# State-space loop, first six steps: the sum of the two turned halves made by output products in PSUM in place of GpSimd's addition

## The chip, the cores and the metric

One core of one Trainium2 chip runs the whole program. The metric is device time in microseconds (us) for one execution; the time before is 1960.57 us, the median of three runs (1959.24, 1960.57 and 1961.91). Five engines work side by side, each through its own instruction stream in order, and meet through semaphores: TensorE (PE, matmuls; its weight loads are listed as PEld), VectorE (DVE), ScalarE (ACT), GpSimd (POOL) and SyncE (SP, which here only issues DMA). TensorE writes its results to PSUM; GpSimd works on SBUF here.

## The reference, cut to what matters

The program is a two-layer encoder over 256 frames of 2048 channels. The change lies in the mixer of the second layer, a state-space model of 128 groups with 16 channels and 64 complex states each:

```
lam_bar = exp(lam * step)
b_bar   = (lam_bar - 1) / lam * b
bu      = einsum('blgh,gph->blgp', u, b_bar)          # complex
h_t     = lam_bar * h_(t-1) + bu_t                    # associative scan over 256 frames
y       = Re(einsum('blgp,ghp->blgh', h, c)) + d * u
g       = gelu(y) @ w_glu ;  x = x + val * sigmoid(gate)
```

So per group: a product into the states, a complex linear recurrence over time, a product out of the states of which the real part is kept, and a direct term. All inputs and outputs are float32.

## The kernel before, in words

Before this stage lies the first layer with its MLP; after it the gated product with `w_glu` (in the code GLU) and the second MLP. All large products split float32 operands into a high and a low part and take three products.

The state-space stage runs in 16 steps (`KC`, counter `c`), each for 128 channels, which are 8 groups in four pairs (`TPC`, index `t`). The two groups of a pair sit on the two halves of the 128 partitions (index `g`), so each small matmul uses 64 rows and 64 columns of the array. Time is cut into 64 blocks of 4 frames. The complex recurrence is made real by a turn: the block inputs `v` (real and imaginary, index `k`) are multiplied by cosines and sines, the two products are combined so that the recurrence has a real factor only, VectorE scans it, and the result is turned back, again with cosines and sines.

Step `c` goes through the engines like this:

- PE `s5_in(c)` (line 1142): 16 products, slot weights times `us`, into the bank of `v`. A slot holds the step's weights and cosines (six slots, loaded by SP ahead of use).
- DVE `s5_rotate(c)` (lines 2241, 2242): `ab` = `v` times cosine, and `v` times sine.
- POOL `s5_turned(c)` (line 2760): `zb`, the two halves of `ab` combined.
- DVE `s5_scan(c)` (lines 2250, 2255, 2256): the scan into the bank `g`, then `pp[..., 0]` = `g` times cosine and `pp[..., 1]` = `g` times sine. The second raises `s5_p`. These three and the two of the rotation make five VectorE operations a step.
- POOL `s5_unturned(c)` (line 2766): `pp[..., 0]` becomes `pp[..., 0]` plus `pp[..., 1]` with `k` exchanged. It raises `s5_sum`.
- PE `s5_out(c)` (lines 1155, 1160): for each `t` two direct products (`direct` times `us`) and four products of the slot's output weights with `pp[..., 0]`, one for each `k` and `g`, accumulated in the bank of `y`. It raises `s5_y`.
- ACT `s5_gelu(c)` (line 1661): gelu of `y`; SP stores it and loads it back in another layout (`yt`); ACT `s5_high` (line 1666) and POOL `s5_low` (line 2772) split that into the operand `A2` of the GLU product and raise `a2_ready`.

A float32 product appears in the trace as two matmuls and two weight loads.

The order on each engine is written out by hand. In TensorE's loop the order of iteration `c` is `s5_in(c + 1)`, `s5_out(c - 2)` and, from `c` = 7, one piece of the GLU product (`glu_piece`, lines 1181 to 1183), six long matmuls at a time. VectorE's iteration is `s5_rotate(c + 1)`, `s5_scan(c)`, with one weight split (line 1829) before `c` = 12. GpSimd's is `s5_turned(c)`, `s5_unturned(c - 1)`, the scaling of later inputs `us` (line 2753) and, from `c` = 5, `s5_low(c - 5)`. After the loop SP issues the remaining GLU weight loads (line 683), behind the last load of `yt` (line 690).

Waits that matter: `s5_scan(c)` waits for `zb` of its step, for the decay factors that ACT writes (line 1652), and before it writes `pp` for `s5_out(c - 2)`; `s5_rotate(c)` waits for `s5_in(c)`; `glu_piece(0)` waits for the low parts of the first two steps.

Of the kernel before, what the change touches and what calls it, by code (L numbers as in the profile page):

```python
# [41 lines left out]
HD = 64  # L42
# [13 lines left out]
NC4 = L // CT  # L56
# [29 lines left out]
NP2 = 32 + NH  # L86
V_ALONE = 13
INPUTS_AHEAD = 3


P_Q = 0
# [64 lines left out]
def trunk_kernel(nc, x, mix_norm_e, w_in_e, conv_w, conv_b, lru_wa, lru_ba, lru_wx, lru_bx, lru_lambda,  # L156
# [4 lines left out]
    with ctx:  # L161
        def sb(name, shape, dt=F32, on=ctx):
            return on.enter_context(nc.sbuf_tensor(name, shape, dt))

        def sem(name):
            return ctx.enter_context(nc.semaphore(name))
# [39 lines left out]
        with ExitStack() as o:  # L206
# [3 lines left out]
            pp = sb("pp", [P, 2, 2, TPC, 2, NC4 + 1], on=o)  # L210
# [167 lines left out]
        s5_p = sem("s5_p")  # L378
        s5_sum = sem("s5_sum")
# [58 lines left out]
        def y_bank():  # L438

            return px[:, 2, 0:L].rearrange("p (t n) -> p t n", t=TPC)  # L440
# [11 lines left out]
        def slot_of(c):  # L452

            n = c % NSLOT
            return slot[:, n, :] if n < 4 else slot_last[:, :] if n == 4 else slot_over_sums[:, :]
# [12 lines left out]
        def out_unit(u):  # L468

            return (u // 4, NU + u % 4) if u < 4 * NU else (u // 4 - NU, u % 4)  # L470
# [17 lines left out]
        def inputs_beside(c):  # L488

            return {0: (3, 4), 1: (5,), 2: (6, 7), 3: (8,), 4: (9, 10), 5: (11,)}.get(c, (c + 6,) if c < KC - 6 else ())  # L490

        def sum_bank(n):

            return px[:, 0 if n in (2, 3) else 3, 0:L]
# [5 lines left out]
        def wide(t, s):  # L500

            return t[:, s].rearrange("p (k a) n -> p k (a n)", k=2)
# [253 lines left out]
        def _(pe):  # L756
            mm = nc.tensor.matmul
# [129 lines left out]
            for a in range(2):  # L887
                last = mm(sum_bank(1)[:, bass.ts(a, P)], ones[:, :], sq[:, a, 0:P], start=True, stop=True)
# [124 lines left out]
            for u in range(8 * NU):  # L1013
                b, n = out_unit(u)
# [10 lines left out]
                for h in range(2):  # L1025
                    for c in range(2):
                        k = 2 * n + c
# [5 lines left out]
                        last = mm(to, low, wide(Wh, u % NU)[:, c], start=False, stop=(k == LC - 1))  # L1033
# [111 lines left out]

            def s5_out(c):

                pe.wait_ge(s5_sum, c + 1)
                if c >= 1:
                    pe.wait_ge(s5_ge, c)  # L1150
                direct = slot_of(c)[:, S_DIR:S_COS].rearrange("p (t n) -> p t n", t=TPC)
                for t in range(TPC):
                    for g in range(2):
                        own = slice(64 * g, 64 * g + 64)
                        mm(y_bank()[own, t, :], direct[own, t], us[own, c, t, :], start=True, stop=False)
                    for k in range(2):
                        for g in range(2):
                            own = slice(64 * g, 64 * g + 64)
                            n = S_OUT + (2 * t + k) * HD
                            last = mm(y_bank()[own, t, :], slot_of(c)[own, n:n + HD], pp[own, c % 2, 0, t, k, 0:NC4],  # L1160
                                      start=False, stop=(k == 1))
                last.then_inc(s5_y, 1)

            turn_back(3, u_banks(3), pair_read, P_GLU)
# [2 lines left out]
            for h in range(2):  # L1167
                n = NC4 // 2
                last = mm(sum_bank(3)[:, h * n:h * n + n], pos4[:, :], sq[:, h, 0:n], start=True, stop=True)
# [46 lines left out]
            for c in range(1, KC):  # L1216
                if c + 1 < KC:
                    s5_in(c + 1)
                if c >= 2:
                    s5_out(c - 2)  # L1220
                if 7 <= c < KC - 1:
                    glu_piece(c - 7)
            s5_out(KC - 2)
            glu_piece(8)
            s5_out(KC - 1)
            glu_piece(9)
            glu_block(0, 5)
# [1212 lines left out]
        def _(pool):  # L2440
# [126 lines left out]
            for j in range(4):  # L2567
                c = slice(2 * j, 2 * j + 2)
# [136 lines left out]
            for g in range(2):  # L2705
                own = slice(64 * g, 64 * g + 64)
# [22 lines left out]
            for i in range(CT):  # L2729
                last = nc.gpsimd.tensor_copy(kdir.rearrange("p c (n i) -> p i c n", i=CT)[:, i], kshift[:, i])  # L2730
# [5 lines left out]
            def input_rows(i):  # L2736

                b = i % 2
                pool.wait_ge(u_stored[b], 16 * (i // 2 + 1))
                if i >= 2:  # L2740
                    pool.wait_ge(u_loaded[b], 16 * (i // 2))
                pool.dma_start(us[:, 2 * i:2 * i + 2].rearrange("p c t n -> p (c t) n"),
                               u_d[2 * i:2 * i + 2].rearrange("c (t q) (j n) -> (q j) (c t) n", t=TPC, j=CT))\
                    .then_inc(u_loaded[b], 16)
# [4 lines left out]
            def s5_input(c):  # L2749

                i = c // 2
                pool.wait_ge(u_loaded[i % 2], 16 * (i // 2 + 1))
                tt(us[:, c], us[:, c], rss[:, :].unsqueeze(1).to_broadcast([P, TPC, NC4]), ALU.mult).then_inc(us_ready, 1)

            def s5_turned(c):

                pool.wait_ge(s5_rot, c + 1)
                if c >= 2:
                    pool.wait_ge(s5_g, c - 1)
                tt(zb[:, c % 2], ab[:, c % 2, 0], ab[:, c % 2, 1, :, ::-1, :], ALU.subtract).then_inc(s5_z, 1)  # L2760

            def s5_unturned(c):

                pool.wait_ge(s5_p, c + 1)
                both = pp[:, c % 2, :, :, :, 1:NC4 + 1]
                tt(both[:, 0], both[:, 0], both[:, 1, :, ::-1, :], ALU.add).then_inc(s5_sum, 1)

            def s5_low(c):

                pool.wait_ge(s5_hi, c + 1)  # L2770
                by_frames = lambda v: v.rearrange("p (n j) -> p n j", j=CT)
                tt(by_frames(A2[:, c, L:2 * L]), yt[:, c % 4, :].rearrange("p (j n) -> p n j", j=CT),
                   by_frames(A2[:, c, 0:L].bitcast(F32)), ALU.subtract).then_inc(a2_ready, 1)

            pool.wait_ge(rss_ready, 1)
            for c in range(1, INPUTS_AHEAD):
                s5_input(c)
            input_rows(KC // 2 - 2)
            for c in range(KC):
                if c == 1:  # L2780
                    input_rows(KC // 2 - 1)
                s5_turned(c)
                if c >= 1:
                    s5_unturned(c - 1)
                for i in inputs_beside(c):
                    s5_input(i)
                if 5 <= c < KC - 2:
                    s5_low(c - 5)
# [32 lines left out]
```

## Time and profile before

| | |
|---|---|
| three runs, us | 1959.24, 1960.57, 1961.91 |
| the profiled execution, us | 1962.12 |
| its span, us | 1960.1 |
| TensorE busy | 1932.6 us, 99% of the span |
| VectorE busy | 1407.3 us, 72% |
| ScalarE busy | 997.4 us, 51% |
| GpSimd busy | 652.2 us, 33% |
| granted TensorE clock, mean over the span | 0.997 |

The span is the profiled execution from its first to its last recorded instruction; its own time is 2.0 us longer. The shares are averages over stages with different limits. The state-space loop takes about 60 us around 1040 to 1100 us of the span, and there VectorE and GpSimd work almost without a break.

### The profile page before, as it was taken

The page shows a single profiled execution, that of the slowest core. Times are in us where ns is not written, and L with a number is a line of the kernel's source. Part 1 is how long each engine was busy: PE and PEld are TensorE (multiplying, and loading weights), DVE is VectorE, ACT ScalarE, POOL GpSimd, SP SyncE. Part 2 cuts the span into 40 slices and gives each one's busy share as a digit, 9 for nine tenths or more (in the row PEclk, how much of TensorE's full clock was granted, in tenths as well). Part 3 has the DMA queues.
Part 4 walks back from the last instruction along what each step waited for, and adds up shares of the span by engine and source line. Part 5 has one row for each costly group of instructions (what it writes and reads, how often), then busy time and mean ns, then how long its engine had stood idle before and what let it go on. Part 6 is the DMA issues. An engine that isn't in the chain of part 4 may idle for free.

```text
span 1960.1 us, 30322 instructions
## 1 busy us (share of the span) xinstructions
PE 1932.6 (99%) x11494; PEld 1632.7 (83%) x11494; DVE 1407.3 (72%) x1613; ACT 997.4 (51%) x1331; POOL 652.2 (33%) x858
## 2 busy tenths in 40 slices
PE   8999999999999999999997999999999999999999
PEld 7888788888888888888887788888888888888887
DVE  6885767755765576566549755588898888979894
ACT  6477654433443444335453544466565655556552
POOL 3493429787777788550008500000000000000000
PEclk9999999999999999999998999999999999999999
DMA  7644577576766666676788666675574747557472
GB/s 228 182 131 140 176 192 212 194 226 204 225 205 223 197 221 206 228 238 219 232 305 281 212 196 187 200 247 172 183 238 149 248 139 254 182 167 247 140 257 87
DMA packets 278422, 400.25 MB, mean 204 GB/s; under 512 B 23328, under 2 KB 185264, under 8 KB 276240
## 3 DMA queue, kind: packets, MB, share of 16 engines
q1 hardware_dynamic: 270864, 371.77, 59.9%
q0 software_dynamic: 5216, 24.52, 4.0%
q8 instruction: 92, 1.51, 0.3%
q10 hardware_dynamic: 2208, 2.11, 0.3%
q14 instruction: 42, 0.34, 0.1%
HBM read 371.87 MB, written 25.17 MB: 203 GB/s over the span
## 4 chain that ended last, share of the span: by engine, by line
PE 92%; issue 2%; DVE 2%; POOL 2%; ACT 1%; DMA 1%; SPq 0%; ACTq 0%; DVEq 0%; POOLq 0%
PE ps L847 16%; PE ps L1260 12%; PE ps L848 8%; PE ps L1261 6%; PE ps L799 5%; PE ps L801 5%; PE ps L800 5%; PE px L1272 3%; PE px L1274 3%; PE px L1273 3%; PE px L1183 1%; PE px L1182 1%; PE px L1181 1%; PE ps L1181 1%; PE ps L1313 1%
## 5 line engine op out<-in xcount | busy, mean ns | idle before, releaser
L1829 DVE TENSOR_TENSOR Wl<-raw,Wh 128x1024 fp32r<-128x1024 f32 x404 | 530.6, 1323 | 369.2 <-ACT Wh L1348 368.0
L1348 ACT ACTIVATE Wh<-raw 128x1024 fp32r<-128x1024 f32 x404 | 423.4, 1058 | 447.4 <-PE ps L801 190.0
L847 PE MATMUL ps<-A,Wh 128*128 128x512 f32 x1336 | 472.0, 398 | 1.8 <-DVE A L1916 1.1
L848 PE MATMUL ps<-A,Wl 128*128 128x256 f32 x1336 | 372.2, 279 | 0.0
L847 PEld LDWEIGHTS ps<-A,Wh 128*128 128x128 f32 x1336 | 250.6, 188 | 63.1 <-issue 4.0
L848 PEld LDWEIGHTS ps<-A,Wl 128*128 128x128 f32 x1336 | 251.5, 188 | 0.2
L2294 DVE TENSOR_TENSOR Vl<-raws,Vh 128x1024 fp32r<-128x1024 f32 x172 | 207.5, 1221 | 34.5 <-ACT Vh L1732 28.8
L799 PE MATMUL ps<-Wh,A 128*128 128x512 f32 x512 | 200.6, 392 | 0.0
L1260 PE MATMUL ps<-A,Vh 128*128 128x512 f32 x572 | 199.9, 394 | 0.0
L801 PE MATMUL ps<-Wh,A 128*128 128x512 f32 x512 | 199.3, 389 | 0.0
L800 PE MATMUL ps<-Wl,A 128*128 128x512 f32 x512 | 199.3, 389 | 0.0
L1261 PE MATMUL ps<-A,Vl 128*128 128x256 f32 x572 | 158.7, 277 | 0.0
L1732 ACT ACTIVATE Vh<-raws 128x1024 fp32r<-128x1024 f32 x116 | 121.2, 1054 | 61.9 <-PE ps L1261 35.9
L1260 PEld LDWEIGHTS ps<-A,Vh 128*128 128x128 f32 x572 | 107.3, 188 | 25.2 <-issue 0.2
L799 PEld LDWEIGHTS ps<-Wh,A 128*128 128x128 f32 x512 | 96.1, 188 | 20.3
L801 PEld LDWEIGHTS ps<-Wh,A 128*128 128x128 f32 x512 | 96.1, 188 | 20.1
L2294 DVE TENSOR_TENSOR Wl<-raws,Wl 128x1024 fp32r<-128x1024 f32 x84 | 101.7, 1221 | 15.1 <-ACT Wl L1732 12.4
L800 PEld LDWEIGHTS ps<-Wl,A 128*128 128x128 f32 x512 | 96.1, 188 | 19.6
L1261 PEld LDWEIGHTS ps<-A,Vl 128*128 128x128 f32 x572 | 107.4, 188 | 0.0
L1260 PE MATMUL ps<-A,Wl 128*128 128x512 f32 x276 | 96.7, 394 | 0.0
L1261 PE MATMUL ps<-A,Wl 128*128 128x256 f32 x276 | 76.6, 277 | 0.0
L1599 ACT ACTIVATE A<-cross 128x512 fp32r<-128x512 f32 (+1 forms) x32 | 20.2, 632 | 106.5 <-DVE cross L2164 106.5
(510 smaller groups left out, 3913.5 us busy)
## 6 DMA issues: line engine op xcount, KB each, us to landing
raw<-in_w_up_dram SPq DMA_DIRECT2D x128, 512.0 KB, 4.1
raw<-in_w_down_dram SPq DMA_DIRECT2D x128, 512.0 KB, 4.4
raws<-in_w_up_dram SPq DMA_DIRECT2D x128, 512.0 KB, 6.9
raws<-in_w_down_dram SPq DMA_DIRECT2D x128, 512.0 KB, 4.4
raw<-in_w_glu_dram SPq DMA_DIRECT2D x64, 512.0 KB, 3.7
raw<-in_w_in_e_dram SPq DMA_DIRECT2D x52, 512.0 KB, 4.1
raw<-in_w_out_e_dram SPq DMA_DIRECT2D x32, 512.0 KB, 4.0
s_params<-stg POOLq DMA_DIRECT2D x16, 1024.0 KB, 6.1
```

The lines of the kernel that those rows point to most:

```text
L799: mm(to, high, wide(Wh, u % NU)[:, c], start=(k == 0), stop=False)
L800: mm(to, high, wide(Wl, u % NU)[:, c], start=False, stop=False)
L801: last = mm(to, low, wide(Wh, u % NU)[:, c], start=False, stop=(k == KC - 1))
L847: mm(ps[:, b + t, :], Wh[:, s, c, cols], A[:, k, :], start=(n == 0), stop=False)
L848: last = mm(ps[:, b + t, 0:L], Wl[:, s, c, cols], A[:, k, 0:L], start=False, stop=(n == KC - 1))
L1260: mm(ps[:, b + t, :], high[:, c, cols], A1[:, k, :], start=(k == 0), stop=False)
L1261: last = mm(ps[:, b + t, 0:L], low[:, c, cols], A1[:, k, 0:L], start=False, stop=(k == KC - 1))
L1272: mm(to, stands(0, 2 * c + h, u), high[:, c], start=(u == 0 and c == 0), stop=False)
L1348: fn(Wh[:, s], raw[:, s], ACT.Copy).then_inc(hi_split, 1)
L1732: fn(slot_parts(p)[0], raws[:, r % NRAW], ACT.Copy).then_inc(slot_hi, 1)
L1829: tt(Wl[:, s], raw[:, s], Wh[:, s].bitcast(F32), ALU.subtract).then_inc(lo_split, 1)
L2294: tt(in_tiles(lo_part, n), of, in_tiles(hi_part, n).bitcast(F32), ALU.subtract).then_inc(slot_lo, 1)
```

## The change

A constant `BOTH_TURNS = 6` is added. For the first six steps GpSimd's addition `s5_unturned` is no longer issued (its call is made only from `c` = 7 on, which is step 6). In these steps `s5_out` waits for `s5_p` (VectorE's two turned halves) and not for `s5_sum`, and after each product with `pp[..., 0, t, k]` it makes a second one, with the same weights and `pp[..., 1, t, 1 - k]`, into the same place of PSUM. A step has then 40 products there in place of 24. From step 6 on all is as before, with `s5_sum` counted from there.

```diff
+BOTH_TURNS = 6
...
-                pe.wait_ge(s5_sum, c + 1)
+                if c < BOTH_TURNS:
+                    pe.wait_ge(s5_p, c + 1)
+                else:
+                    pe.wait_ge(s5_sum, c + 1 - BOTH_TURNS)
...
                             last = mm(y_bank()[own, t, :], slot_of(c)[own, n:n + HD], pp[own, c % 2, 0, t, k, 0:NC4],
-                                      start=False, stop=(k == 1))
+                                      start=False, stop=(k == 1 and c >= BOTH_TURNS))
+                            if c < BOTH_TURNS:
+                                last = mm(y_bank()[own, t, :], slot_of(c)[own, n:n + HD],
+                                          pp[own, c % 2, 1, t, 1 - k, 0:NC4], start=False, stop=(k == 1))
...
                 s5_turned(c)
-                if c >= 1:
+                if c >= 1 + BOTH_TURNS:
                     s5_unturned(c - 1)
```

## Rows read from the trace of the kernel before

**Rows 1.** Chain that ended last, 1020 to 1125 us: shares; then start, length, what.
```profile
by line: issue 30.5%; POOL us L2753 7.7%; POOL pp L2766 7.6%; PE px L1160 7.3%; PE ps L1181 7.3%; POOL zb L2760 6.4%; PE ps L1182 5.7%; PE ps L1183 5.7%; PE px L1142 5.2%; POOL A L2772 5.2%; DMA raw<-in_w_glu_dram 4.2%; PE px L1155 3.9%; DV
...
1071.77 1.08 PE px L1142 x32
1072.84 0.12 PE px L1155 x4
1072.96 0.23 PE px L1160 x8
```
**Rows 2.** VectorE in order of time: start, length, line, operation, tiles, shapes.
```profile
1043.65 0.68 DVE L2256 TENSOR_TENSOR pp<-px,slot 128x512 f32<-128x512 f32 x1
...
1058.28 0.68 DVE L2256 TENSOR_TENSOR pp<-px,slot_last 128x512 f32<-128x512 f32 x1
1058.88 0.68 DVE L2241 TENSOR_TENSOR ab<-px,slot 128x512 f32<-128x512 f32 x1
...
1061.94 0.68 DVE L2256 TENSOR_TENSOR pp<-px,slot_over_sums 128x512 f32<-128x512 f32 x1
...
1074.11 0.68 DVE L2242 TENSOR_TENSOR ab<-px,slot_last 128x512 f32<-128x512 f32 x1
1074.78 1.23 DVE L2250 TENSOR_TENSOR_SCAN px<-px,zb 128x512 f32<-128x512 f32 x1
...
1077.85 0.68 DVE L2242 TENSOR_TENSOR ab<-ps,slot_over_sums 128x512 f32<-128x512 f32 x1
1078.67 1.23 DVE L2250 TENSOR_TENSOR_SCAN px<-px,zb 128x512 f32<-128x512 f32 x1
...
1081.15 0.68 DVE L2241 TENSOR_TENSOR ab<-px,slot 128x512 f32<-128x512 f32 x1
```
**Rows 3.** GpSimd in order of time, columns as in Rows 2.
```profile
1059.13 1.18 POOL L2766 TENSOR_TENSOR pp<-pp 128x512 f32<-128x512 f32 x1
...
1064.85 0.85 POOL L2772 TENSOR_TENSOR A<-yt,A 128x256 fp32r<-128x256 f32 x1
...
1073.48 1.27 POOL L2760 TENSOR_TENSOR zb<-ab 128x512 f32<-128x512 f32 x1
...
1077.37 1.27 POOL L2760 TENSOR_TENSOR zb<-ab 128x512 f32<-128x512 f32 x1
```
**Rows 4.** TensorE matmuls in order of time; in brackets idle before and releaser.
```profile
1046.19 0.48 PE L1155 MATMUL px<-us,slot 64*64 64x64 f32 x4 [2.85 <-POOL pp L2766]
...
1048.81 1.18 PE L1142 MATMUL px<-us,slot_last 64*64 64x64 f32 x32
...
1056.62 0.33 PE L1155 MATMUL px<-us,slot 64*64 64x64 f32 x4 [1.01 <-POOL pp L2766]
...
1057.53 0.22 PE L1160 MATMUL px<-pp,slot 64*64 64x64 f32 x1
1057.58 0.22 PE L1155 MATMUL px<-us,slot 64*64 64x64 f32 x1
...
1063.86 0.45 PE L1142 MATMUL px<-us,slot 64*64 64x64 f32 x8 [1.17 <-issue]
...
1065.84 0.47 PE L1181 MATMUL ps<-Wh,A 128*128 128x512 f32 x1
...
1079.83 1.15 PE L1142 MATMUL px<-us,slot 64*64 64x64 f32 x32
```
**Rows 5.** ScalarE in order of time, columns as in Rows 4.
```profile
1063.65 0.66 ACT L1666 ACTIVATE A<-yt 128x256 fp32r<-128x256 f32 x1 [1.23 <-DMA yt<-s_y_d]
```
**Rows 6.** Stretch of 2 us: busy by engine (instructions), granted clock, DMA share, GB/s.
```profile
1046.00:1048.00 2.00, 1.81 (x34) 1.81 (x36) 1.97 (x4) 0.59 (x1) 2.00 (x3) 0.50 1.03 323
```
**Rows 7.** DMA queues, 1040 to 1105 us: packets, MB, share of 16 engines.
```profile
q8 instruction: 10, 0.16, 1.0%
```
**Rows 8.** SyncE and TensorE behind the loop, columns as in Rows 4.
```profile
1108.34 35.16 SPq L683 DMA_DIRECT2D raw<-in_w_glu_dram  x17
...
1115.16 0.50 PE L1181 MATMUL ps<-Wh,A 128*128 128x512 f32 x1 [0.74 <-DVE Wl L1829]
```

## The prediction

> **What bounds the kernel now.** I read the shares of the engines first: TensorE is busy for 99% of the span, so what a stage gains or loses only counts where TensorE waits. Then the chain of waits over the stretch of the state-space loop [rows 1]. It puts 7.6% on GpSimd's addition, 7.7% on its scaling of inputs and 6.4% on its turn. Read alone, this says that GpSimd sets the pace and that taking six additions away saves six times 1.18 us [rows 3], 7.1 us. The order of time on VectorE says otherwise [rows 2]. From the end of one step's output turns to the next it is 1061.94 - 1058.28 = 3.66 us, and the next operation starts 0.60 us behind the one before (58.28, 58.88) though each takes 0.68: five operations in a row, no gap. GpSimd runs beside it just fast enough. It makes VectorE wait at two places only: the scan at 1074.78, which could have started at 1074.11 + 0.60 = 1074.71 but had its operand at 73.48 + 1.27 = 74.75 [rows 2, 3], and the one at 1078.67, which could have started at 78.45 but had its operand at 77.37 + 1.27 = 78.64. Together 0.07 + 0.22 = 0.29 us. TensorE waits for GpSimd's additions before the output products (2.85 and 1.01 us in the rows) [rows 4], but nobody waits for TensorE there: these are gaps that VectorE's pace leaves.
>
> From 1065.84, when the GLU pieces join in, TensorE is nearly as tight. Its products for step 12 run from 1079.83 for 1.15 us, to 1080.98, and VectorE takes them up at 1081.15 [rows 2, 4]: 0.17 us to spare. At this place TensorE's lateness becomes VectorE's.
>
> VectorE's end of the loop then sets the rest: last turns, last output products, gelu, store, reload; behind the reload SP issues the GLU weights at 1108.34, and TensorE waits 0.74 us for their split at 1115.16 [rows 8]. A shift of VectorE at step 12 arrives there whole, and behind it TensorE has no gap that would take it up.
>
> **The change part by part.**
>
> *GpSimd.* Six additions of 1.18 us go, 7.1 us of its work. Its own timetable gains less, since its low parts wait for others: the one at 1064.85 [rows 3] needs ScalarE's high part, which ends at 1063.65 + 0.66 = 1064.31, after a wait for a reload [rows 5]. So it can come 0.5 us earlier, not 7. That is enough for the two late operands: the 0.29 us go. Worth 0 to -0.29; I take -0.29, since the lateness is only 0.04 and 0.19 above the earliest start.
>
> *TensorE's added products.* 16 float32 products a step are 32 matmuls. In the chain eight such matmuls take 0.23 us and four direct ones 0.12 [rows 1], so a step's output now takes 4 x 0.35 = 1.40 us, the added part is 4 x 0.23 = 0.93 us, and it becomes 2.33; six steps make 5.6 us. The input products take 1.08 [rows 1]. Together 3.41 us, against VectorE's 3.66: a step still fits, with 0.25 us left. This cover is where I cost the 5.6 us at nothing. Without it (all on the path) they are the upper bound, 5.6 us.
>
> *The wait moved.* `s5_out` waits for VectorE's second turn. In step 0 that ends at 1043.65 + 0.68 = 1044.33, so the first output products start near 1044.4 in place of 1046.19 [rows 2, 4], 1.8 us sooner; in step 4 near 1059.0 in place of behind the addition, 1059.13 + 1.18 = 1060.3 [rows 3]. Behind the wait stand the next input products and later the GLU pieces. For step 4: turn ends 1058.96, products 1059.0 to 1061.35, input products for step 8 to 1062.43; step 5's turn ends 1061.94 + 0.68 = 1062.62, products 1062.7 to 1065.0. The first GLU piece could then start at 1065.2 (when GpSimd's low part is there, 1064.31 + 0.85), 0.65 sooner than 1065.84. This step alone: 0 to -0.29, because TensorE ahead of VectorE gains nothing.
>
> *The clock.* Around the first output products TensorE has a granted clock of 0.50, that is 1.2 GHz, after a gap of 2.85 us without work [rows 4, 6]; they last from 1046.19 to 1048.81, 2.62 us for what takes 1.40 later. If the longer ones run at this level too they take 2.62 x 80/48 = 4.4 us, 1044.4 to 1048.8: as late as before, then 0.25 us a step is caught up. Cost 0 by step 5; a shorter gap before them (1.2 us) may leave the clock at 2.4 GHz, worth nothing either.
>
> *Instructions.* The added products are 96 x 4 = 384 instructions. Instructions come in packets: ten of together 0.16 MB over the loop [rows 7], 16 KB each. Once in the loop TensorE stood still in the middle of a run of 32 products without any semaphore, 1.17 us up to 1063.86, "issue" [rows 4]; other times the packets came while it waited for GpSimd or worked on long matmuls. I read this stop as a late packet. Now the waits for GpSimd that hid them shrink to 0.25 us a step and there are about one and a half packets more. Bounds: none visible (0), or one for each of five packets in steps 2 to 7 (5.9 us less the 1.5 us of cover). I take one stop of 1.17 us, as before. With it the first GLU piece starts at 1065.0 + 1.17 less up to 0.25 of cover, 1065.9 to 1066.2, 0.1 to 0.35 late; step 12's input products end at 1081.1 to 1081.3, and VectorE takes them up 0.0 to 0.2 us behind its time before. The gain of 0.29 is spent on TensorE's lateness.
> The Trainium skill (Runtime: NRT & Kernel Launch, section "Instruction fetch mechanics") says that the stream comes in 16 KiB blocks of 256 instructions and that the cost of crossing a block is mostly hidden. The packet size agrees [rows 7]; the stop of 1.17 us [rows 4] is not hidden. By that rule the sum is -0.29 us, by the row +0.1.
>
> *DMA.* Gelu's store and the slots' reloads follow `s5_y` and can only come earlier; the first by about 1.8 us less what its longer products take, later ones by little, since VectorE's scans and ScalarE's order between them stay. Nobody waited for them in the loop; I cost them at nothing.
>
> Sum of the likeliest case: -0.29 + 0.4 = +0.1 us on the profiled execution, whose own time is 1962.12 us, 1.55 above the median of the runs. On the median, 1960.57 + 0.1 = 1960.7 us.
>
> **The rivals.**
>
> *No stop at all.* TensorE arrives 0.65 us early, the 0.29 are kept: 1960.3. For it: most of the ten packets left no gap. Against: TensorE's old waits hid some.
>
> *Two or three stops.* The first GLU piece then starts 1.2 to 2.6 us late, VectorE at step 12 1.1 to 2.5: 1961.7 to 1963.1. For it: short matmuls use up the instructions held ready faster than long ones do.
>
> *The two halves no longer run side by side* (the slower side). Before, products alternate between the two halves of the partitions, here two of one half stand behind each other, four matmuls in a row. If a half could only start when all matmuls ahead of it in the stream have started, each group of eight matmuls (one `t`, one `k`) would take 6 places in place of 4 (0.23 us for 4 pairs gives 0.058 a place): eight groups x 2 x 0.058 = 0.93 us more a step, 3.26 for the output and 4.34 us in all against 3.66. TensorE then falls back by 0.7 us a step: 1044.4 + 6 x 3.26 + 5 x 1.08 = 1069.4, the first GLU piece 3.5 us late, with a stop 4.7, and VectorE at step 12, its 0.17 used up, 3.4 to 4.5 behind: 1963.9 to 1965.1. It decides from the point where a step of TensorE passes 3.66 us. Against it: at 1057.53 an output matmul started before a direct one of 1057.58 that stands ahead of it in the program [rows 4], so the halves do pass each other.
> The Trainium skill (TensorE: Matmul & The Clock Gate, section "Part 3: Packing small matmuls — row/col tiling") holds matmuls for strictly in order of start and end; by that this rival is the forecast, 3.4 to 4.5 us slower. The two rows at 1057.5 disagree with it.
>
> *GpSimd was the pace after all.* Then up to 7.1 us go: 1953.5. For it the chain, against it VectorE without a gap. VectorE's 3.66 us a step are not touched.
>
> **How the numbers follow.** Likeliest (one stop, +0.1) 0.42; no stop (-0.3) 0.25; two or three 0.22; halves in order 0.06; GpSimd's pace 0.02; something not seen 0.03. The range reaches from the no-stop case less the spread of the runs before (1.3 below their median) to three stops, with a little of the spread: 1958.8 to 1963.5. Gain or loss of over 0.2% (3.9 us), about what a measurement of this kernel can tell from no change, would need 1956.6 or 1964.5. Faster than that: the case of GpSimd's pace and half of what is not seen, 0.04. Slower: the upper part of the halves in order and a case of four stops, 0.05. Within: 0.91.
>
> **What would show it.** Right: VectorE's step still 3.66 us from 1044 to 1066 us, the scans of steps 9 and 10 without their gaps, no addition on GpSimd before step 6, about 80 matmuls in an output step over some 2.3 us in pairs 0.058 us apart, and the first GLU piece within 0.7 us of 1065.84. Wrong: a step of VectorE shorter than 3.6 us (GpSimd was the pace); an output step of 3.2 us (halves in order); stops of TensorE with "issue" in more than one step, or VectorE waiting for input products before step 12. A time under 1958.8 or over 1963.5 would mean that a wait that I count as cover was none.

## The result, and the profile after

The changed kernel took 1966.20 us (median of 14 runs, 1964.67 to 1968.36), the kernel before 1960.81 us (14 runs of the same sessions, 1959.24 to 1963.73). The ratio is 1.0025, with a 95% interval of 1.0018 to 1.0032: 5.4 us slower, where I had forecast no change. The profiled execution has a span of 1964.4 us, against 1960.1. Its shares (first part of the page) say nothing of this; TensorE is as full as before:

```profile
PE 1935.8 (99%) x11686; PEld 1636.3 (83%) x11686; DVE 1407.7 (72%) x1613; ACT 995.4 (51%) x1331; POOL 640.6 (33%) x852
```

The order of time on VectorE, after, with the columns of [rows 2] (L2248 and L2249 rotate, L2257 scans, L2262 and L2263 turn):

```profile
1042.39 0.68 DVE L2263 TENSOR_TENSOR pp<-px,slot 128x512 f32<-128x512 f32 x1
...
1058.81 1.22 DVE L2257 TENSOR_TENSOR_SCAN px<-px,zb 128x512 f32<-128x512 f32 x1
1061.14 0.69 DVE L2262 TENSOR_TENSOR pp<-px,slot_over_sums 128x512 f32<-128x512 f32 x1 [1.10 <-PE px L1167]
...
1064.19 1.23 DVE L2257 TENSOR_TENSOR_SCAN px<-px,zb 128x512 f32<-128x512 f32 x1 [0.57 <-POOL zb L2767]
1066.78 0.69 DVE L2262 TENSOR_TENSOR pp<-px,slot 128x512 f32<-128x512 f32 x1 [1.36 <-PE px L1167]
...
1069.84 1.23 DVE L2257 TENSOR_TENSOR_SCAN px<-px,zb 128x512 f32<-128x512 f32 x1 [0.58 <-POOL zb L2767]
...
1072.65 0.69 DVE L2248 TENSOR_TENSOR ab<-ps,slot 128x512 f32<-128x512 f32 x1 [0.25 <-PE ps L1143]
...
1076.72 0.69 DVE L2248 TENSOR_TENSOR ab<-px,slot_last 128x512 f32<-128x512 f32 x1 [0.32 <-PE px L1143]
...
1080.78 0.69 DVE L2248 TENSOR_TENSOR ab<-ps,slot_over_sums 128x512 f32<-128x512 f32 x1 [0.31 <-PE ps L1143]
...
1082.27 1.23 DVE L2257 TENSOR_TENSOR_SCAN px<-px,zb 128x512 f32<-128x512 f32 x1 [0.21 <-POOL zb L2767]
...
1085.47 0.69 DVE L2248 TENSOR_TENSOR ab<-px,slot 128x512 f32<-128x512 f32 x1 [0.65 <-PE px L1143]
```

The loop starts 1.26 us earlier in this profile (second turn of step 0 at 1042.39, before at 1043.65), so times are compared from there. Through step 4 nothing differs. In step 5 the turn waits 1.10 us: it writes the buffer that the output products of step 3 still read. From there to the rotation of step 12 nine waits follow, 5.35 us by their brackets (5.85 from start to start, since VectorE otherwise starts 0.08 us ahead of the end of the operation before; 0.29 were there before). That rotation comes 43.08 us behind the second turn of step 0; before it was 1081.15 - 1043.65 = 37.50 [rows 2]. So 5.58 us are lost here, and the later stages carry them: TensorE's first product behind the late weight split stood at 1115.16 - 1043.65 = 71.51 [rows 8] and is now at 1119.41 - 1042.39 = 77.02, 5.51 later.

Why TensorE is late, in its own order of time, after (columns of [rows 4]; L1159 direct products, L1164 and L1167 output products of the first and second half, L1143 input products, L1188 GLU):

```profile
1043.12 0.33 PE L1159 MATMUL px<-us,slot 64*64 64x64 f32 x4 [0.98 <-DVE pp L2263]
1043.29 0.33 PE L1164 MATMUL px<-pp,slot 64*64 64x64 f32 x4
1043.40 0.33 PE L1167 MATMUL px<-pp,slot 64*64 64x64 f32 x4
...
1045.50 1.15 PE L1143 MATMUL px<-us,slot_last 64*64 64x64 f32 x32
...
1049.26 0.21 PE L1167 MATMUL px<-pp,slot 64*64 64x64 f32 x1 [1.39 <-issue]
...
1054.72 0.21 PE L1159 MATMUL px<-us,slot 64*64 64x64 f32 x1 [1.52 <-issue]
...
1060.12 0.21 PE L1164 MATMUL px<-pp,slot 64*64 64x64 f32 x1 [1.44 <-issue]
...
1066.22 0.28 PE L1164 MATMUL px<-pp,slot_last 64*64 64x64 f32 x3 [2.15 <-issue]
...
1069.87 0.50 PE L1188 MATMUL ps<-Wh,A 128*128 128x512 f32 x1
...
1119.41 0.50 PE L1188 MATMUL ps<-Wh,A 128*128 128x512 f32 x1 [0.55 <-DVE Wl L1836]
```

Four times TensorE stands still in the middle of a run of short products, released by nothing that the profile shows: 6.50 us together. Before there was one such stop, of 1.17 us [rows 4]. The first GLU piece comes 27.48 us behind the origin instead of 1065.84 - 1043.65 = 22.19, 5.3 us late.

The lateness spreads over ScalarE and GpSimd, two views of after:

```profile
1061.07 0.38 ACT L1668 ACTIVATE yb<-px 128x256 f32<-128x256 f32 x1 [4.06 <-PE px L1167]
1061.35 0.65 ACT L1673 ACTIVATE A<-yt 128x256 fp32r<-128x256 f32 x1
```

```profile
1062.07 0.85 POOL L2779 TENSOR_TENSOR A<-yt,A 128x256 fp32r<-128x256 f32 x1 [4.81 <-ACT A L1673]
1062.89 1.26 POOL L2767 TENSOR_TENSOR zb<-ab 128x512 f32<-128x512 f32 x1
```

ScalarE takes its operations in order; the gelu (L1668) waits 4.06 us for late outputs, the high part (L1673) stands behind it, GpSimd's low part waits for that, and GpSimd's turn `zb`, which stands behind the low part, is then late for VectorE's scan of 1064.19. GpSimd had nothing to do for 4.81 us and still delayed VectorE.

### The profile page after: what moved, and what is told of

The parts are those of the page before. It is cut to its first block, busy times and chain, and to the rows that moved or that the text cites. A ratio compares the mean times of both kernels' runs of the same rounds, so it can differ in the third digit from the quotient of the medians.

```text
span 1964.4 us, 30700 instructions
## 1 busy us (share of the span) xinstructions
PE 1935.8 (99%) x11686; PEld 1636.3 (83%) x11686; DVE 1407.7 (72%) x1613; ACT 995.4 (51%) x1331; POOL 640.6 (33%) x852
## 4 chain that ended last, share of the span: by engine, by line
PE 95%; DVE 2%; ACT 1%; issue 1%; DMA 1%; SPq 0%; ACTq 0%; DVEq 0%
PE ps L848 15%; PE ps L1267 12%; PE ps L849 8%; PE ps L800 6%; PE ps L802 6%; PE ps L801 6%; PE ps L1268 6%; PE px L1279 3%; PE px L1281 3%; PE px L1280 3%; PE px L1188 1%; PE px L1189 1%; PE px L1190 1%; PE ps L1188 1%; PE ps L1322 1%; PE ps L1320 1%
```

## Experiments

Three theories. *Late packets*: TensorE stands still for instructions; the loop's short products use up a packet before the next is there. *Array time*: 0.93 us more a step leave no room, whatever they consist of. *GpSimd*: the loss comes from the removed additions and the changed order there. Ten kernels ran.

**The moved wait alone**, the added products left out (the output lacks the second turned half in six steps):

```diff
...
-                            if c < BOTH_TURNS:
-                                last = mm(... pp[own, c % 2, 1, t, 1 - k, 0:NC4], start=False, stop=(k == 1))
```

> The changed kernel with its moved wait and without GpSimd's six additions, but with the sixteen added products of each step left out, so that y lacks the second turned half in six steps. Theory P (late instruction packets: each packet of 256 instructions is asked for only when the last is nearly used up, takes over 2 us, and stops TensorE for 1.4 us or more where it runs short float32 products back to back): TensorE has 2.4 us of products in a step of 3.66 and its waits hide the packets; at most one stop that reaches anybody; the time is that of the kernel before, -0.3 to +0.5 us. Theory W (the added array time of 0.93 us a step is what does not fit): the same, -0.3 to +0.3. Theory G (the removal of GpSimd's additions and the earlier wait put GpSimd's in-order low parts in front of the turn and hold VectorE): the loss stays, +3 to +6 us.

Measured: 1960.17 us, ratio 0.9995 (0.9986 to 1.0004). TensorE's waits, 1043 to 1067 us (who, for whom, sum, times, longest), and its DMA traffic from 1045 to 1066 us (packets, MB, share of 16 engines):

```profile
PE px L1159 <- DVE pp L2260: 2.1, 3, 1.1
PE px L1143 <- issue: 1.8, 1, 1.8
PE ps L1143 <- issue: 1.5, 1, 1.5
PE px L1159 <- issue: 0.6, 1, 0.6
PE px L1164 <- issue: 0.5, 1, 0.5
```

```profile
q1 hardware_dynamic: 4886, 6.67, 94.6%
```

No loss, so the additions and the order on GpSimd aren't its cause. The stops are there all the same, four of them (1.49, 0.58, 1.76 and 0.46 us in order of time, 4.3 us): a step of TensorE takes at most 1.40 + 1.15 = 2.55 us here, and the 1.1 us that are left of VectorE's 3.66 take them up. Also, this bounds what the idea could give here: by the interval no more than 0.14%.

**Other work in place of the added products.** In place of their lines, one long matmul behind each `t`:

```diff
+                    if c < BOTH_TURNS:
...
+                        mm(glu_bank(0, 0, 0), wide(Wh, 0)[:, 0, 0:P], wide(Wh, 0)[:, 1], start=True, stop=True)
```

> As e1_single (second turned half left out), but with four long matmuls a step (128x128 by 512, 0.23 us each, into a bank that nobody reads) in place of the sixteen added products: the same 0.93 us of array time a step in 8 instructions where the change has 64. Theory P: no stop of TensorE that reaches VectorE; within 0.5 us of the kernel before. Theory W: the same loss as the change, +4 to +6 us. Theory G: +3 to +6.

Measured: 1966.10 us, ratio 1.0023 (1.0014 to 1.0033). TensorE in order of time:

```profile
1044.82 0.49 PE L1169 MATMUL ps<-Wh 128*128 128x512 f32 x1
...
1045.74 0.49 PE L1169 MATMUL ps<-Wh 128*128 128x512 f32 x1
```

A quarter of a step takes 0.92 us where 0.35 went: 0.57 for a matmul that takes 0.23 behind its like (next run). The rest comes with the change of shape to and fro. The step grew by 2.3 us, not 0.93: no test of the theories. (The dots stand for one wait, before the first of them, for the operand.) So three long ones together, at the step's end:

```diff
+                if c < BOTH_TURNS:
...
+                    for i in range(3):
+                        mm(glu_bank(0, 0, 0), wide(Wh, 0)[:, 0, 0:P], wide(Wh, 0)[:, 1], start=True, stop=True)
```

> The kernel with the moved wait and no additions, without the added products, and in their place three long matmuls (128x128 weights, 512 columns) at the end of each of the first six output steps, into a bank that nobody reads; the output lacks the second turned half in these steps. About the same added array time as the change (0.93 us a step) in 6 instructions a step instead of 64. Theory 'late packets' (the loss is TensorE standing still for instructions, and the added instructions are what brings it): stops as without any added work, time at most 0.5 us over the kernel before. Theory 'array time' (0.93 us a step are too many whatever they consist of): +4 to +6 us, as the change.

Measured: 1960.69 us, ratio 0.9999 (0.9990 to 1.0008). TensorE in order of time, and all its waits from 1043 to 1067 us:

```profile
1047.64 0.33 PE L1159 MATMUL px<-us,slot 64*64 64x64 f32 x4
...
1049.19 0.97 PE L1171 MATMUL ps<-Wh 128*128 128x512 f32 x3
1050.08 1.27 PE L1143 MATMUL ps<-us,slot_over_sums 64*64 64x64 f32 x32
1051.30 0.33 PE L1159 MATMUL px<-us,slot 64*64 64x64 f32 x4
```

```profile
PE px L1159 <- DVE pp L2265: 0.9, 1, 0.9
```

The output step takes 2.44 us (1047.64 to 1050.08), more than the change's 2.38 (1043.12 to 1045.50); TensorE's whole step is 3.66, VectorE's to the hundredth, and nothing is lost. Array time by itself is refuted. And with 6 long matmul instructions in a step in place of 64 short ones there is no stop left. I read it so that the next instructions have time to come while the long ones run; this run alone doesn't show it.

**The instructions without the array time**, first with tiny products (64x4 weights), then with the weights whole and only the columns cut to 4, both into an unread bank:

```diff
+                            if c < BOTH_TURNS:
+                                mm(ps[64 * g:64 * g + 4, 0, 8 * t:8 * t + 4], slot_of(c)[own, n:n + 4],
+                                   pp[own, c % 2, 0, t, k, 0:4], start=True, stop=True)
```

> As before without the added products, and in their place 16 tiny products a step (64 x 4 weights, 4 columns) into a part of a bank that nobody reads; the output lacks the second turned half in these steps. Same number of added instructions as the change, half its added array time or less. Theory 'late packets': VectorE waits for TensorE as in the change, +2 to +5 us. Theory 'array time': a step still fits, 0 to +0.5 us.

Measured: 2003.92 us, ratio 1.0214 (1.0200 to 1.0228). TensorE in order of time:

```profile
1066.24 0.19 PE L1165 MATMUL ps<-pp,slot 64*4 64x4 f32 x2
1066.36 0.47 PE L1167 MATMUL px<-pp,slot 64*64 64x64 f32 x2
1066.76 0.19 PE L1165 MATMUL ps<-pp,slot 64*4 64x4 f32 x2
```

Two tiny matmuls and two full ones take 0.52 us here, but at half the clock: from 1047.5 to 1108 us the granted clock is 0.50, behind some 4 us of such mixed products without a gap. At a granted clock of 1.00 the same four took 0.37 us (1043.58 to 1043.95); in the change four full ones take 0.12. So a change of the tile's shape costs more than the product, and the halved clock comes on top. Both theories missed, and the run decides nothing between them.

```diff
+                                mm(ps[64 * g:64 * g + 64, 0, 8 * t:8 * t + 4], slot_of(c)[own, n:n + HD],
+                                   pp[own, c % 2, 0, t, k, 0:4], start=True, stop=True)
```

> The kernel with the moved wait and no additions, with the added products cut from 64 to 4 columns and written to a part of a bank that nobody reads (weights 64 x 64 as in the change, so no change of tile shape between products); the output lacks the second turned half in six steps. The same 64 added instructions a step as the change, with at most its array time, somewhere between half and all of 0.93 us a step. Theory 'late packets': stops of 1.4 us or more that VectorE waits for, +2 to +6 us. Theory 'array time': a step of 3.0 to 3.4 us still fits, no stops that count, 0 to +0.5 us.

Measured: 1967.14 us, ratio 1.0034 (1.0021 to 1.0046). All waits of TensorE, 1043 to 1067 us:

```profile
PE ps L1165 <- issue: 2.6, 1, 2.6
PE px L1167 <- issue: 1.1, 1, 1.1
PE px L1159 <- DVE pp L2263: 1.0, 1, 1.0
```

Stops and a loss like the change's, as the packets theory has it, though not by stops alone: from 1051.0 to 1054.0 and from 1061.1 to 1063.9 us the granted clock is 0.50. And an output step takes the same 2.38 us here (direct products at 1043.35, input products at 1045.73): cutting the columns saved no array time, so the two theories aren't set apart by this run alone.

**The added work with the additions kept**: the kernel before, and 16 more products a step into an unread bank.

```diff
+                            if c < BOTH_TURNS:
+                                mm(ps[own, 0, t * NC4:t * NC4 + NC4], slot_of(c)[own, n:n + HD],
+                                   pp[own, c % 2, 0, t, k, 0:NC4], start=True, stop=True)
```

> The kernel before, with GpSimd's additions and the wait for them kept, and sixteen more products a step in the first six steps, of the same form as the change's but into a bank that nobody reads: 384 instructions more. Theory P: four or five stops of 1.4 to 2.2 us in steps 2 to 7 as in the changed kernel, and since the products start later the time is +5 to +8 us. Theory W: +4 to +8 as well, without stops. Theory G: nothing of the loss, 0 to +1 us.

Measured: 1967.11 us, ratio 1.0032 (1.0022 to 1.0042), as slow as the change with every addition in place. The packets theory had wanted four or five stops from here on; the trace shows two, of 2.74 and, at 1078.46, 0.98 us. TensorE's largest stop, and the stretch behind it (columns: busy by engine, clock, DMA share, GB/s):

```profile
1061.15 0.21 PE L1162 MATMUL ps<-pp,slot 64*64 64x64 f32 x1 [2.74 <-issue]
```

```profile
1061.90:1065.30 3.40, 3.40 (x70) 3.40 (x68) 2.59 (x5) 1.42 (x3) 2.13 (x3) 0.50 0.45 110
```

Behind the stop of 2.74 us the granted clock is 0.50 (1.2 GHz) for 3.4 us: a stop can cost a second time. In the change's own trace this did not happen: its clock is 1.00 from 1043.1 to 1070.0 us.

**Three steps instead of six**: `BOTH_TURNS = 3`.

> The changed kernel with BOTH_TURNS = 3 in place of 6: 192 added instructions, and from step 3 on the steps are as before, with 1.2 us a step in which TensorE waits. Theory P: one or two stops in the first three steps, made good by step 6; -0.3 to +1.5 us. Theory W: half the loss, +2.5 to +3. Theory G: half the loss, +1.5 to +3.

Measured: 1965.51 us, ratio 1.0022 (1.0013 to 1.0031). TensorE's first stop:

```profile
1050.77 0.26 PE L1167 MATMUL px<-pp,slot 64*64 64x64 f32 x1 [2.35 <-issue]
```

Half the added products, nearly the whole loss; all three theories had less. The first stop is longer than any in the change, and the clock adds to it: it is 0.50 from 1051.0 to 1054.0 us behind this stop, and from 1068.0 to 1074.0 us, where the trace has a third one of 0.97 us at 1068.33. So the loss doesn't go by the number of added products; how much of it is stops and how much clock isn't separated.

**The GLU pieces later.** With them TensorE needs 4.07 us a step (1072.65 to 1076.72 between rotations that wait for it, above), so I took it that they keep it from catching up.

```diff
-                if 7 <= c < KC - 1:
-                    glu_piece(c - 7)
+                if 9 <= c < KC - 1:
+                    glu_piece(c - 9)
...
-            glu_piece(8)
+            for n in (6, 7, 8):
+                glu_piece(n)
```

> The change, with the nine GLU pieces of the loop put two steps later (from the output of step 9 on, the last three behind the output of step 14). If lateness stays because the pieces leave TensorE no room to catch up (4.1 us a step against VectorE's 3.66): without them in steps 7 and 8 it makes up to 3 us good, the loop ends 1 to 3 us sooner than in the change, time +1 to +4 us over the kernel before. If the lateness that counts has another cause (GpSimd's order, the scans): no difference to the change, +5 to +6 us.

Measured: 1968.56 us, ratio 1.0036 (1.0023 to 1.0050), 7.3 us over the kernel before in the same sessions and above both expected ranges; the interval overlaps the change's. TensorE's stops in the steps that were to catch up:

```profile
1072.27 0.97 PE L1143 MATMUL ps<-us,slot 64*64 64x64 f32 x25 [3.21 <-issue]
1078.40 0.27 PE L1164 MATMUL px<-pp,slot 64*64 64x64 f32 x2 [2.25 <-issue]
```

My reading failed: with the long matmuls put off, stops of 3.21 and 2.25 us come in iterations 8 and 9 of TensorE's loop, where the change has none. It fits the run with three long matmuls a step that the pieces give the packets time.

**Empty queues.** The change, with the slots' reloads from step 6 on cut to 64 columns a DMA (later steps work on stale parameters), and as a control the kernel before with the same cut:

```diff
-                sp.dma_start(slot_of(c)[:, S_IN:S_OUT], par_d[c][:, S_IN:S_OUT]).then_inc(...)
+                end = S_IN + 64 if c >= NSLOT else S_OUT
+                sp.dma_start(slot_of(c)[:, S_IN:end], par_d[c][:, S_IN:end]).then_inc(...)
```

and so for `S_OUT` to `S_ALL`.

> The change, with the reloads of the operator slots from step 6 on cut to 64 columns each (later steps work on stale parameters), so that the DMA queues carry far less while the first steps run. If the instruction packets come late because the queues are full: TensorE's stops shrink from 1.4 to 2.2 us to under 1 us, and the time is 0 to +2 us over the kernel before. If a packet's delay is its own: stops and time as in the change, +4 to +6 us.

> The kernel before, additions and all, with the reloads of the operator slots from step 6 on cut to 64 columns each (later steps work on stale parameters): the control to the run of the change with the same cut, which took 1959.7 us. If full queues cost the change its 5 us by late instruction packets, and the light reloads give the kernel before little: 1958.5 to 1961 us, within 1.5 us of that run, and the stop of 1.17 us near 1063 us goes. If the light reloads merely make the loop and what follows shorter in any kernel, and hide a loss of the change that is still there: 1954 to 1956 us.

Measured: the change with light reloads 1959.67 us, ratio 0.9993 (0.9984 to 1.0002); the kernel before with light reloads 1960.26 us, 0.9994 (0.9985 to 1.0003). The DMA queues of the change and of the change with light reloads, 1045 to 1066 us:

```profile
q1 hardware_dynamic: 3666, 5.19, 78.6%
q8 instruction: 4, 0.07, 1.2%
```

```profile
q1 hardware_dynamic: 5099, 1.69, 32.7%
q8 instruction: 6, 0.10, 1.9%
```

All waits of TensorE from 1043 to 1067 us, first in the change with light reloads, then in the control:

```profile
PE px L1161 <- DVE pp L2265: 1.0, 1, 1.0
PE px L1169 <- issue: 0.4, 1, 0.4
```

```profile
PE px L1157 <- POOL pp L2768: 6.7, 5, 2.8
```

This settles it. All 384 added instructions and all their array time are there, more instruction packets pass in these 21 us (6 against 4), and of 6.50 us of stops 0.4 are left, with no loss. The control excludes that light reloads gain 5 us by themselves; in it the stop of [rows 4] is gone too. So the change is slow because TensorE's instructions come late *through full DMA queues*, and its own stream of short products has no room for it: where nothing interrupts it, 2.38 us for the output products and 0.93 for the input products (1055.83 to 1056.76, start to start), 3.31 of a 3.66 us step.

The change's own trace ties the stops to packets. From the end of one stop to the end of the next lies the same number of recorded instructions each time, 127 matmuls and 127 weight loads (columns: start and end of the stretch, length, busy time and number of PE, PEld, DVE, ACT and POOL, clock, DMA share, GB/s):

```profile
1049.20:1054.70 5.50, 3.94 (x127) 3.86 (x127) 5.47 (x9) 1.46 (x3) 3.38 (x5) 1.00 0.82 261
1054.70:1060.10 5.40, 3.95 (x127) 3.81 (x127) 5.30 (x7) 0.92 (x2) 1.95 (x2) 1.00 0.89 277
```

From the third stop to the fourth it is the same count again. In the DMA views of short stretches an instruction packet starts at 1046.6, 1052.5, 1057.8 and 1063.8 us, one ahead of each stop's end, 2.2 to 2.7 us before it. In the kernel before one starts at 1061.6, 2.3 us ahead of the end of its stop. So a packet's own way is the same there; what differs is how soon it starts. Behind the first three stops of the change the next packet starts 3.1 to 3.6 us later, with the 16 engines' share at 0.81 to 0.89 in between; behind the fourth, where the share falls to 0.31 from 1066.6 to 1067.4 us, 1.2 us later; with light reloads 1.5 us behind the stop that is left (its end at 1048.45, the packet at 1049.95), at a share of 0.10.

Left open: when TensorE asks for a packet, and how it waits in the queues, isn't shown.

## Why the prediction was wrong, step by step

*GpSimd and VectorE.* Right. VectorE's step is 3.66 us wherever TensorE is in time, and taking away the additions alone is worth nothing that can be measured (0.9995). The chain's 7.6% for GpSimd's addition [rows 1] was no price.

*The added products.* Right in size: an output step of 2.38 us against the 2.33 worked out, pairs 0.058 us apart (1043.29, 1043.40: four matmuls in 0.12). The rival "halves in order" is out, its step would have been 3.26. The input products take 0.93 us from start to start, not 1.08, so 0.35 us a step are left and not 0.25. That such a step fits into VectorE's is also right, as the runs with three long matmuls and with light reloads show.

*The wait moved.* TensorE starts 0.73 us behind the start of step 0's second turn, as forecast. The clock came out on its better side: from 1044 to 1050 us it is 1.00 after, where 0.50 stood in [rows 6].

```profile
1044.00:1050.00 6.00, 4.48 (x142) 4.26 (x140) 5.93 (x9) 1.49 (x3) 4.94 (x6) 1.00 0.77 222
```

*Instructions.* This step failed: "I take one stop of 1.17 us, as before." Four came, of 1.39 to 2.15 us. They brought 5.4 us; my upper bound for this part, five stops of 1.17 us less 1.5 us of cover, was 4.4. I had read the one visible stop as one late packet in ten. By the runs it was the one that no wait covered: the run with the moved wait alone shows four stops, 4.3 us, in the stretch in which TensorE had waited for GpSimd [rows 4], without a single added product. The mechanism was among the rivals ("two or three stops", and a case of four among the slower ones); its count and size decided the sign.

The Trainium skill (Runtime: NRT & Kernel Launch, section "Instruction fetch mechanics") says the cost of crossing a block is mostly hidden. With light reloads that holds, 0.4 us of stops in 24 us; with full queues it doesn't, 6.50 us in the change.

*DMA.* "I cost them at nothing" was the same mistake from the other side: I asked who waits for the reloads' data, and nobody does; but their traffic delays what TensorE executes: with the reloads cut, the queues' share went from 78.6 to 32.7% and the stops from 6.50 to 0.4 us.

*The cover* was small, as forecast. By an estimate, a stop costs some 0.2 us more from start to start than its bracket, which counts from the end of the matmul before; four stops then cost some 7.3 us, and five margins of 0.35 us take up 1.75 of it, which leaves 5.5, near the 5.58 that VectorE lost. In the change nothing is made good later: from the first GLU piece on TensorE's step of 4.07 us is the longer one.

## What to carry to other kernels

Before an engine's waits are taken away, ask what else arrived during them. Where a long run of short matmuls meets full DMA queues, ask of each instruction packet whether a wait or a long matmul covers it; here an uncovered one cost 1.4 to 2.2 us. One visible stop before a change is a sample of the uncovered packets, not of all. A queue's traffic can delay an engine that reads none of its data.

## What the hardware showed unexpectedly

- Cutting the added products' moving columns from 64 to 4, with the same 64x64 float32 weights, saved nothing: 2.38 us an output step either way.
- Mixing tile shapes is dear: 0.37 us for two 64x4 and two 64x64 matmuls at a granted clock of 1.00 (0.12 for four of one shape), and 0.34 us beside its own 0.23 for one 128x128 matmul between 64x64 ones.
- Wherever TensorE stops in mid-run in these kernels from 1043 us on, the stop ends 2.2 to 2.8 us behind the start of an instruction packet, with full queues and with light ones.
- After a stop of 2.74 us TensorE ran 3.4 us at a granted clock of 0.50; after the change's stops of 1.39 to 2.15 us the clock stayed at 1.00. The length of the stop alone doesn't decide it: with the added products cut to 4 columns the clock fell to 0.50 behind a stop of 1.12 us, and with the GLU pieces later behind one of 1.83.
